# Summing the sparse selections of the gate build in PSUM through diagonal weights

### What is the reference?

```python
best, pos = lax.top_k(cand, PEER_TOPK)
idx = jnp.take_along_axis(cand_idx, pos, axis=-1)
gates = jax.nn.softmax(best, axis=-1).astype(xn.dtype)
...
def block(args):
    xt, it, gt = args
    u = expert_u[it]
    v = expert_v[it]
    act = jax.nn.gelu(jnp.einsum("td,ted->te", xt, u), approximate=False)
    return jnp.einsum("te,ted->td", gt * act, v)
```

### What was edited?

STEPS_FIRST becomes 34, one selection step in each group and two in groups 15 and 31, and the later stages have 18 fewer. For the 32 selections from 27 to 58 ScalarE writes a diagonal 128x128 matrix of the weights (identity times the weight column, two buffers), and TensorE multiplies it with the v row in two products of 512 columns, accumulated in PSUM banks 0 and 1; they replace VectorE's add. TensorE does this behind the next group's gate products. At the end of the gate build VectorE adds the two banks to H, and the first down tile waits for that.

```diff
@@ -150,7 +150,16 @@
 PAIRS = ([("sparse", 0, 0)] + [("dense", b, 2 * n) for b in range(2) for n in range(PH // 2)]
          + [("sparse", 0, 2)] + [("sparse", 0, 4), ("sparse", 0, 6)] + [("sparse", 1, 2 * n) for n in range(PH // 2)])
 STEPS_START = 9 * PAIR_STEPS
-STEPS_FIRST = 16
+STEPS_FIRST = 34
+SUM_FROM = STEPS_START
+SUM_TO = STEPS_START + STEPS_FIRST - 2
+
+
+def group_steps(g):
+
+    return g * STEPS_FIRST // 32, (g + 1) * STEPS_FIRST // 32
+
+
 STEPS_SECOND = 0
 STORED = 6
 STEPS_TOTAL = NSP + 2
@@ -377,6 +386,7 @@
         HOT_J = region(8192, 2, BANK_T, NKEY)
         HOT_I = ring_flat[:, 3072:5120].rearrange("p (s t i) -> p s t i", s=2, t=BANK_T)
         KEPT = [region(29184, 512), region(30720, 512)] + [region(8192 + 512 * n, 512) for n in range(4)]
+        DIAG = [region(29696 + P * n, P) for n in range(2)]
         IOTA = stats[:, 128:256]
         GD = region(12288, HALF_I, TD)
         IDX = region(28672, NSP).bitcast(U32)
@@ -877,6 +887,17 @@
                     ins = pe.transpose(psum[6 + b][:, n * P:(n + 1) * P], DSEL[b][:, n, :], ident)
                 ins.then_inc(S("sel_turned"), 1)
 
+            def sparse_sum(q):
+                if not SUM_FROM <= q < SUM_TO:
+                    return
+                pe.wait_ge(S("diag_made"), q - SUM_FROM + 1)
+                if q == SUM_FROM:
+                    pe.wait_ge(S("v_added"), q)
+                for k in range(2):
+                    ins = pe.matmul(psum[k][:], DIAG[q % 2], UV[q % UVS][:, D + 512 * k:D + 512 * (k + 1)],
+                                    start=(q == SUM_FROM), stop=(q == SUM_TO - 1))
+                ins.then_inc(S("v_added"), 1)
+
             def gates_build():
                 pe.wait_ge(S("gelu_done"), HALF_I)
                 for g in range(GROUPS):
@@ -889,6 +910,9 @@
                         ins = pe.matmul(bank[:, at:at + NKEY], HOT_J[:, g % 2, t, :], HOT_I[:, g % 2, t, :],
                                         start=True, stop=True)
                     ins.then_inc(S("hot_used"), 1)
+                    if g:
+                        for n in range(*group_steps(g - 1)):
+                            sparse_sum(STEPS_START + n)
 
             def up_tile(i):
                 pe.wait_ge(S(f"du_landed{i % DS}"), 16 * (i // DS + 1))
@@ -909,6 +933,8 @@
                 pe.wait_ge(S(f"dv_landed{i % DS}"), 16 * (i // DS + 1))
                 if i % HALF_I == 0:
                     pe.wait_ge(S("gates_applied"), GROUPS * (i // HALF_I + 1))
+                if i == 0:
+                    pe.wait_ge(S("early_sum_added"), 2)
                 for b in range(2):
                     for k in range(2):
                         ins = pe.matmul(psum[2 * b + k][:], GD[:, i % HALF_I, b * P:(b + 1) * P],
@@ -1390,6 +1416,11 @@
                 act.wait_ge(S("dot_gelu"), q + 1)
                 act.activation(WQ[:, c:c + 1], ACTS[:, c:c + 1], ACT.Copy, scale=GATE[:, q:q + 1])\
                    .then_inc(S("weight_made"), 1)
+                if SUM_FROM <= q < SUM_TO:
+                    act.wait_ge(S("weight_made"), q + 1)
+                    if q >= SUM_FROM + 2:
+                        act.wait_ge(S("v_added"), q - 1)
+                    act.activation(DIAG[q % 2], ident, ACT.Copy, scale=WQ[:, c:c + 1]).then_inc(S("diag_made"), 1)
 
             def pair_steps_act(n, tiles):
                 tiles_act(tiles[0:2])
@@ -1451,7 +1482,7 @@
                     hot_act(g)
                 if g:
                     gates_stage(g - 1)
-                if g % 2:
+                for _ in range(*group_steps(g)):
                     sparse_act()
             gates_stage(GROUPS - 1)
             for i in range(NKEY):
@@ -2028,7 +2059,7 @@
                 sparse_at[0] += 1
                 if m < NSP:
                     sparse_dot(m)
-                if m >= 2:
+                if m >= 2 and not SUM_FROM <= m - 2 < SUM_TO:
                     sparse_add(m - 2)
 
             def gates_apply(g):
@@ -2061,9 +2092,14 @@
                                       ALU.mult).then_inc(S("hot_i"), 1)
                     if g:
                         gates_apply(g - 1)
-                    if g % 2:
+                    for _ in range(*group_steps(g)):
                         sparse_step()
                 gates_apply(GROUPS - 1)
+                dve.wait_ge(S("v_added"), SUM_TO)
+                for k in range(2):
+                    hs = H[:, 0, k * 512:(k + 1) * 512]
+                    dve.tensor_tensor(hs, hs, psum[k][:], ALU.add).then_inc(S("early_sum_added"), 1)
+                dve.wait_ge(S("early_sum_added"), 2)
 
             def kept_apply(g):
                 dve.wait_ge(S(f"kept_landed{g % STORED}"), 16 * (g // STORED + 1))
```

### Where does the old version spend its time?

How to read it: one execution, slowest core, us unless ns; L and a number is a source line. 1 busy time by engine, 2 the same in 40 slices (tenths; PEclk the granted TensorE clock), 3 DMA queues, 4 the chain that set the end, 5 groups by cost and what they waited for, 6 DMA issues and landing times.

```text
span 3168.1 us, 29120 instructions
## 1 busy us (share of the span) xinstructions
PE 2617.4 (83%) x10750; PEld 1889.7 (60%) x10750; DVE 1706.1 (54%) x3114; ACT 818.1 (26%) x1960; POOL 940.8 (30%) x440
## 2 busy tenths in 40 slices
PE   7988898799985597967973999299898786999877
PEld 6768687578875554644641333188543345887665
DVE  1875432339878877677677766700252733455112
ACT  3122122132234411111110111221354402333221
POOL 6714376411111122222222222427100024344242
PEclk9989699899997798988986999698798798999889
DMA  3210042118774398988988999332101001222221
GB/s 133 90 48 14 4 143 73 53 63 305 270 243 144 140 378 356 416 342 357 409 353 302 369 405 410 119 107 93 63 1 40 1 27 53 94 93 104 92 70 60
DMA packets 101644, 541.79 MB, mean 171 GB/s; under 512 B 11232, under 2 KB 11872, under 8 KB 56704
## 3 DMA queue, kind: packets, MB, share of 16 engines
q1 hardware_dynamic: 64640, 271.48, 23.6%
q0 software_dynamic: 36864, 268.45, 21.7%
HBM read 529.40 MB, written 10.49 MB: 170 GB/s over the span
## 4 chain that ended last, share of the span: by engine, by line
PE 51%; DVE 21%; DMA 20%; issue 5%; ACT 3%; POOL 0%; DVEq 0%; ACTq 0%; SPq 0%; POOLq 0%
DMA ring<-in_expert_uv,area 10%; PE psum L541 10%; PE psum L542 10%; PE psum L543 10%; DMA area<-in_expert_uv,area 6%; PE psum L904 5%; DVE H L2023 4%; DMA ring<-in_expert_ut 2%; PE psum L1033 2%; PE psum L1022 2%; PE psum L889 2%; PE psum L1148 2%; PE psum L1028 1%; DVE ring L2015 1%; DVE area L1738 1%
## 5 line engine op out<-in xcount | busy, mean ns | idle before, releaser
L904 PE MATMUL psum<-XT,ring 128*128 128x256 f32 x2048 | 469.6, 387 | 109.0 <-ACT area L1418 100.3
L574 POOL TENSOR_TENSOR ring_rounded<-ring,ring_rounded 128x2048 fp32r<-128x2048 f32 (+3 forms) x97 | 436.6, 4502 | 317.9 <-ACT ring_rounded L580 313.6
L914 PE MATMUL psum<-ring,area 128*128 128x512 f32 x1024 | 469.6, 605 | 73.1 <-DVE area L2071 50.0
L904 PEld LDWEIGHTS psum<-XT,ring 128*128 128x128 f32 x2048 | 392.6, 194 | 207.9 <-issue 144.8
L570 POOL TENSOR_TENSOR ring_rounded<-ring,vec 128x2048 fp32r<-128x2048 f32 x55 | 200.7, 3649 | 661.3 <-DMA ring<-in_stream 648.6
L914 PEld LDWEIGHTS psum<-ring,area 128*128 128x128 f32 x1024 | 192.9, 192 | 311.8 <-issue 243.6
L542 PE MATMUL psum<-area_rounded,ring_rounded 128*128 128x512 f32 (+2 forms) x968 | 374.5, 387 | 0.0
L541 PE MATMUL psum<-XT_rounded,ring_rounded 128*128 128x512 f32 (+1 forms) x904 | 357.5, 395 | 17.9 <-DVE area_rounded L593 10.9
L543 PE MATMUL psum<-XT_rounded,ring_rounded 128*128 128x512 f32 (+1 forms) x904 | 354.6, 392 | 0.0
L2373 POOL DMA_INDIRECT ring<-in_expert_uv,area x154 | 158.3, 1028 | 657.6 <-DVE H L2023 612.1
L2015 DVE CUSTOM_DVE_ANT_0 ring<-ring,area 128x1024 f32<-128x1024 f32 x154 | 188.3, 1223 | 159.4 <-DMA ring<-in_expert_uv,area 159.3
(11 more groups left out here) (384 smaller groups left out, 3745.9 us busy)
## 6 DMA issues: line engine op xcount, KB each, us to landing
ring<-in_stream SPq DMA_DIRECT2D x90, 1024.0 KB, 4.8
ring<-in_expert_ut SPq DMA_DIRECT2D x128, 512.0 KB, 7.0
ring<-in_expert_uv SPq DMA_DIRECT2D x128, 512.0 KB, 9.0
kept_gates<-area SPq DMA_DIRECT2D x32, 256.0 KB, 2.0
area<-kept_gates SPq DMA_DIRECT2D x32, 256.0 KB, 3.8
ring<-in_stream SPq DMA_DIRECT2D x4, 2048.0 KB, 7.5
ring<-in_stream SPq DMA_DIRECT2D x7, 512.0 KB, 3.4
ring<-in_expert_uv,area POOLq DMA_INDIRECT x154, 8.6
```

The costliest lines, as they stand in the source:

```text
L574: pool.tensor_tensor(low, raw, high.bitcast(F32), ALU.subtract).then_inc(S("weights_split"), 1)
L904: ins = pe.matmul(bank[:, 0:TD], DU[:, i % DS, c, :], XD[:, c, :], start=(c == 0), stop=(c == KC - 1))
L914: ins = pe.matmul(psum[2 * b + k][:], GD[:, i % HALF_I, b * P:(b + 1) * P], DV[:, i % DS, k * 512:(k + 1) * 512], start=(i == 0), stop=(i ...
```

### How fast was the old version?

| | before |
|---|---|
| median of 3 runs | 3172.03 us (3168.76 to 3172.85) |
| profiled execution | 3170.24 us, its span 3168.1 us |
| granted TensorE clock, mean | 0.898 of full speed |
| PE / DVE / ACT / POOL busy | 2617.4 / 1706.1 / 818.1 / 940.8 us |
| selection's dot, L2015 on DVE | 1223 ns each |
| selection's add, L2023 on DVE | 1280 ns each |
| up tile's matmul, L904 on PE, x2048 | 387 ns each |
| down tile's matmul, L914 on PE, x1024 | 605 ns each |
| first to last group of the gate build | about 934 to 1107 us |
| tile stages behind it, to the last selection | about 1107 to 2005 us |

### Faster or slower?

The kernel now needs 0.96% less time.

The changed kernel takes 3138.83 us (median of 5, 3133.84 to 3147.53) against 3172.03 us before (median of 5, 3160.4 to 3174.71): a ratio of 0.9904, 95% interval 0.988 to 0.9929. It is 33 us faster, outside the predicted range, whose low end was 3155.

What follows compares the result with a forecast made beforehand. The prediction took VectorE waiting for ScalarE's copy to bound the gate build, and full DMA engines and TensorE the third stage between top-k pairs. +28 us there and -20 us in the tile stages gave +8 us: 3180 us, between 3155 and 3207.

Steps and rivals of the forecast that it cites:

- the chain: Gate build: ScalarE's 3.63 us one-hot tile starts only after the even group's dot, delaying its gate copy and VectorE's following work.
- the size: Gate build: a loop of 12.7 us a pair instead of 11.08, 25 us over 16 pairs, +28 us in all.
- what lay outside the plain pairs: Gate build: the two doubled selections and the final adds, 3 us more.
- the new products would lengthen the loop at TensorE's low clock: Gate build: at TensorE's lower clock the new products would lengthen the loop further; no size given.
- the step that failed: First 64 tiles: TensorE full at 49.42 of 50 us between top-k pairs, so 12 selections fewer save only 15 us.
- 10 us taken back: First 64 tiles: 10 us lost because gathers from selection 64 on wait for the top-k pair after the gate build.
- The empty ring at the first top-k pair: Right after the gate build: gathers from selection 64 on wait for that pair with none under way, costing 10 us.
- The fourth stage: Last 64 tiles: 6 selections fewer save about 2.6 us each, 15 us, since TensorE finishes before the end there.
- The case that was to hold the other side: Tile stages: DMA bandwidth alone sets them, 18 transfers save 47 us; with 10 back and 28 added, 3163 us.

### Why was the prediction wrong?

The change moves 18 of the 256 selections into the gate build (the loop over 32 groups that makes the gate matrix), out of the two tile stages behind it (the third, with a down and an up tile at a time, and the fourth, with the last down tiles), and lets TensorE add 32 of them. The forecast was 8 us slower; the kernel became 33 us faster (3172.03 to 3138.83).

**The main cause of the gain is that 18 selections leave the tile stages, where each was worth 3.05 us, for the gate build, where the DMA engines were idle most of the time (share 0.40; with the change 0.63).** With the move alone and all 34 selections still added by VectorE, the tile stages fell from 584.2 and 277.2 us to 553.0 and 254.3 us, the gate build grew by 33.8 us, and the kernel took 3149.45 us against 3167.13. The accumulation by TensorE gives the rest, and its worth depends on the move. Alone, with 16 selections as before, it made the gate build 23.4 us shorter (3149.6 us against 3167.13). With 34 selections it took only 8.2 us off the gate build, where VectorE waited 47.6 us for ScalarE's copies instead of 17.1 us. So the two single gains of 17.7 and 17.5 us come near the measured 33 us in their sum, but the stages do not add up that way: in the gate build +33.8 and -23.4 us would make +10.4, and it was +25.6.

- **The gate build: the chain was right, the size partly by luck.** The prediction had a longer loop, since ScalarE's one-hot tile must now wait behind the even group's selection: 12.7 us a pair of groups instead of 11.08, and +28 us in all. Measured are 12.20 us and +25.6 us, and the timeline shows the chain as told: ScalarE idles 3.71 us for the dot, makes the tile from 1053.28 to 1056.9, and VectorE waits 2.69 us for the copy behind it. But 16 pairs were booked with 25 us more and took 18 us more, and what lay outside the plain pairs was booked with 3 us and took nearly 8. The second selection of group 15 alone cost 5.6 us: its diagonal has no free buffer, and ScalarE stood 4.51 us. The two errors nearly cancel. The prediction also feared that the new products would lengthen the loop at TensorE's low clock; the granted clock rose instead, from 0.73 to 0.88 (945 to 1085 us).

- **The third stage: the step that failed.** The prediction read TensorE's 49.42 busy us of 50 between the top-k pairs as a limit of its own, and so gave the 12 selections that leave only 15 us, when their transfers at 2.6 us would be 31; with 10 us taken back, 5 us were left. The stage became 32.0 us shorter, with the same products. With half of the down products left out of it, TensorE was busy 372 us instead of 441 (from 1136 us to about the stage's end), and the kernel took 3171.15 us, ratio 1.0006: TensorE only waited 171 us for the gelus instead of 100. With half of each down row not transferred it took 3152.96 us, ratio 0.9952. Two engines looked full in the same window; only one had work that could not wait. TensorE's 100 us of waiting in the stage, 30 times, was in the same trace and spoke against a limit there.

- **What sets the stage.** Its DMA engines show a share of 1.02 and 13 gathers in 50 us between two top-k pairs, before and after. The Trainium skill, page "DMA: Bandwidth & Descriptors", section "Specifications", gives 435 GB/s as the ceiling into SBUF; the 50 us windows of this case reach 418 GB/s at most, just under it. But that is not the whole of it. Half of each down row left out, 16 MB, shortened the stage by 14.4 us, and 12 gathers fewer, 12.6 MB, by 32.0 us. With the add one step behind the dot instead of two, so that a slot of the ring is free earlier, the kernel took 3129.3 us against 3165.51, with all bytes unchanged. So the pace is set by nearly full DMA engines between the top-k pairs, and by a ring of five slots for the gathers that is too shallow to keep them full around those pairs, in the tail and, to a lesser degree, in the fourth stage (398 GB/s became 418 from 1850 to 1900 us).

- **The empty ring at the first top-k pair: seen, and not paid in the end.** The prediction took 10 us back because selections from 64 on can be gathered only after that pair. GpSimd did stand 24.1 us for it, and VectorE's next dot 8.02 us. Yet the stage is 32.0 us shorter, as much as the 12 transfers at 2.6 us. By their share the DMA engines idled 8.5 us in the first 25 us of the stage (0.66) and some 26 us in the rest (0.95 of 526.9 us); in the kernel before it was 1.5 and 34 us, so the same 35 us in all. Why the later stretches lost less was not tried.

- **The fourth stage: right in sign, too small.** For 6 selections the prediction gave 15 us, at 2.6 us each, the time of 1 MB at 405 GB/s. Measured are 22.9 us, 3.8 us each, and 21.0 us of them are a tail behind TensorE's last product, 24.4 us long before and 3.4 us now. The DMA share in it was only 0.62, so bytes did not set its pace. The depth of the ring did: with the add one step behind the dot instead of two, so that four gathers are on their way and not three, the tail was 2.3 us (1955.1 to 1957.4) with no selection fewer. A further selection taken from there would meet TensorE's last product; that this ends the gain was not tried.

- **The sum.** Booked were +28 - 5 - 15 = +8 us; the trace has +25.6 - 32.0 - 22.9 - 1.4 = -30.7 us, and 27 of the 38.7 us between them lie in the third stage. The case that was to hold the other side, bandwidth alone, gave 3163 us and was too high as well, since it had the same 10 us taken back and no tail.

### What carries over to other kernels?

If two engines are full in the same window, a busy share doesn't say which of them sets the pace. Look for the one that also waits elsewhere in the same stage for the other's work: time taken from it goes into that waiting. Price a step that leaves a stage by the stage's own pace, here 3.85 us a selection, as the upper bound and by its bytes, 2.6 us, as the lower one (measured were 2.7 us in the third stage and 3.8 us in the fourth), and look at the end for a tail in which such steps run alone. In a loop over three engines, the place of a new small operation in an engine's order can cost more than its duration: 0.9 us of work for one selection held up a 3.6 us tile until a dot was done. Two changes made together are not worth the sum of their single gains: the accumulation took 23.4 us off the gate build alone and 8.2 us beside the move.

### What did the runs show of the hardware?

- Leaving out bytes can make a stage slower. Half of the rows of a tile, onto 64 of 128 partitions, landed in 11.3 us and pulled the rate at full DMA share down to 335 GB/s (3215.65 us against 3165.51); half of each row onto 128 partitions landed in 9.3 us, at 392 GB/s (3152.96 us against 3167.13).
- More gathers in flight at full DMA engines only lengthen each: 12.3 us to land instead of 8.7 at the same 416 GB/s. The kernel was 36 us faster (3129.3 us against 3165.51) because the engines were full for more of the time: over 1136 to 1640 us the rate rose from 375 to 393 GB/s.
- In the gate build the granted clock was 0.73 (945 to 1085 us) with TensorE busy 54% of the time. With the move alone it was 0.62 at 53%, with the new products too 0.88 at 71%, and 16 gate products took 2.02 us in many groups (the 2.4 GHz level), where 3.77 us (the 1.2 GHz level) was common before. This shortens TensorE's part of the loop; at 34 selections VectorE waits for ScalarE's copy behind the one-hot tile, so little of it is seen in the time.
